# GLA projections by seven products of quarters, and kdT from the chunk's total decay, in a hybrid decoder layer on eight cores

### Which function is being tuned?

```python
# x: (4, 4096, 2048); 4 GLA heads (dk 128, dv 256), 16 sliding-window query heads of 64
def gla_mixer(q, k, v, gk, g_out, norm_w):          # chunked gated linear attention
    qc = to_chunks(q) * (dk ** -0.5)
    kc, vc, gc = to_chunks(k), to_chunks(v), to_chunks(gk)
    bc = jnp.cumsum(gc, axis=3)                     # cumulative log decay within a chunk
    def step(state, inp):
        qb, kb, vb, bb = inp
        o_inter = jnp.einsum('bhcd,bhde->bhce', qb * jnp.exp(bb), state)
        ...
        k_dec = kb * jnp.exp(b_last - bb)
        new_state = state * jnp.exp(b_last[:, :, 0, :, None]) + jnp.einsum('bhcd,bhce->bhde', k_dec, vb)
        return new_state, o_inter + o_intra
    ...
    o = o * lax.rsqrt(jnp.mean(jnp.square(o), axis=-1, keepdims=True) + RMS_EPS)
    return o * norm_w * jax.nn.silu(g_out)

def reference(...):
    proj = jnp.einsum('bsd,de->bse', x, w_in[l])
    q_g, k_g, v_g, g_g, gk_lo, q_s, k_s, v_s = jnp.split(proj, pts, axis=-1)
    gk = jax.nn.log_sigmoid(gk_lo @ w_gk2[l] + b_gk[l]) / GATE_TAU
    mix = jnp.concatenate([gla_mixer(q_g, k_g, v_g, gk, g_g, ...), swa_mixer(q_s, k_s, v_s, sinks)]) @ w_out[l]
    x = layer_norm(ALPHA * x + mix)
    x = layer_norm(ALPHA * x + jnp.square(jax.nn.relu(x @ w_up[l])) @ w_down[l])
    return x
```

### What was edited?

The four projections of a head become two products by quarters. For k and q together the weight [K; Q] (each 2048 x 128) is a 2 x 2 matrix of quarters over the halves of the model dimension, x is one over the halves of the dimension and of the tokens, and seven products of 8 matmuls (m1 to m7) with sums of quarters take the place of eight; for v and g the same with 256 columns, each product in two PSUM banks. VectorE builds four sums of x once a pass (`tsum`; `t_three` overwrites a quarter of x, which GpSimd loads again behind the last head, `xback`, before `sproj` of the second group); GpSimd builds k_one, k_three, g_one, g_three and VectorE k_two, k_four, g_two, g_four for each head, partly in place in the ring slot. Part sums shared by two outputs are copied out by ScalarE (`kcopy`, `gcopy`), and VectorE adds them (`kadd`, `gadd`, `v_d`). kdT is k times exp(c/16), times the total decay eC of its chunk (four instructions of 128 columns a half), where ScalarE made a second exponential by four instructions before. The sigmoid (`sigma`, `silu`) is done in pairs, half of it behind the start of the next head. Chunk units are woven at half a unit for each product, where it was one for each projection, and PSUM banks are given out by age, skipping those in which a sum is still open. `sigma`, `silu`, `kexp` and `kout` draw no woven units.

```diff
 def gla_order(hd):
-    o = [("kproj", hd, 0), ("kproj", hd, 1), ("qproj", hd, 0), ("qproj", hd, 1)]
-    return o + [("vproj", hd, tq) for tq in range(4)] + [("gproj", hd, tq) for tq in range(4)]
+    o = [("kq", hd, "m1")] + ([("sigma", hd - 1, 1)] if hd else [])
+    o += [("kq", hd, "m2"), ("kq", hd, "m5")] + ([("silu", hd - 1, 2), ("silu", hd - 1, 3)] if hd else [])
+    o += [("kexp", hd, 0), ("kout", hd, 0), ("kq", hd, "m6"), ("kexp", hd, 1), ("kq", hd, "m3"), ("kout", hd, 1), ("kq", hd, "m7")]
+    o += [("vg", hd, "m1", 0), ("kq", hd, "m4"), ("vg", hd, "m2", 0), ("vg", hd, "m1", 1), ("vg", hd, "m2", 1), ("vg", hd, "m5", 0), ("vg", hd, "m5", 1),
+          ("vg", hd, "m6", 0), ("vg", hd, "m3", 0), ("vg", hd, "m6", 1), ("vg", hd, "m3", 1), ("vg", hd, "m7", 0), ("vg", hd, "m7", 1),
+          ("sigma", hd, 0), ("vg", hd, "m4", 0), ("silu", hd, 0), ("silu", hd, 1), ("vg", hd, "m4", 1)]
+    return o
...
+    at = [i for i, unit in enumerate(o) if unit[0] == "sproj"]
+    for i, what in ((7, "three"), (6, "four"), (5, "two"), (4, "one")):
+        o.insert(at[i] + 1, ("tsum", what))
...
-    o += weave(gla_order(0), (b0, 0.75))
-    o += weave(gla_order(1), (b0, 0.4), (g0, 1.0)) + list(g0)
-    o += weave(gla_order(2), (b0, 0.3), (g1, 1.0)) + list(g1) + list(b0)
-    o += weave(gla_order(3), (g2, 1.0)) + list(g2)
+    o += weave(gla_order(0), (b0, 0.4))
+    o += weave(gla_order(1), (b0, 0.25), (g0, 0.5))
+    o += weave(gla_order(2), (b0, 0.2), (g1, 0.5)) + list(b0)
+    o += weave(gla_order(3), (g2, 0.5)) + [("sigma", 3, 1), ("silu", 3, 2), ("silu", 3, 3)]
...
-                i = uses[0] % 8
+                i = next(i for i in oldest if i not in going_on) if oldest else uses[0] % 8
...
+                if g == 1 and half == 1 and c == 0:
+                    h.wait_ge(*at("xback", p))
...
-            def kproj(p, hd, half):
-                if half == 0:
-                    h.wait_ge(*ring_at(("wkq", p, hd)))
-                w = slot(("wkq", p, hd), 128)
-                bk = bank(("kproj", p, hd, half), ("kdT", p, hd, half))
-                full(chain16(bk[:, :], lambda kc: w[:, kc, :], lambda kc: XV[p][:, kc, half * 512:(half + 1) * 512]), "kproj", p, hd, half)
...
+            def over(key, before, *emptied):
+
+                i = place[before]
+                for event in held[i]:
+                    h.wait_ge(*at(*event))
+                held[i] = emptied
+                seat[key], place[key] = ps[i], i
+                return ps[i]
...
+            def kq(p, hd, m):
+
+                name = ("wkq", p, hd)
+                key = ("kq", p, hd, m)
+                if (hd, m) == (0, "m1"):
+                    oldest.extend((uses[0] + i) % 8 for i in range(8))
+                if m == "m1":
+                    h.wait_ge(*ring_at(name))
+                    bk, left, right = bank(key, ("kcopy", p, hd, m)), wquarter(name, 0, 0), xquarter(p, 0, 0)
+                    going_on.add(place[key])
+                elif m == "m2":
+                    bk, left, right = bank(key, ("kadd", p, hd, 0)), wquarter(name, 0, 1), xquarter(p, 1, 0)
+                elif m == "m5":
+                    h.wait_ge(*at("k_one", p, hd))
+                    if hd == 0:
+                        h.wait_ge(*at("t_one", p))
+                    bk, left, right = bank(key, ("kcopy", p, hd, m)), k_one, t_one
+                    going_on.add(place[key])
+                elif m == "m6":
+                    h.wait_ge(*at("k_two", p, hd))
+                    if hd == 0:
+                        h.wait_ge(*at("t_two", p))
+                    bk, left, right = over(key, ("kq", p, hd, "m1"), ("kcopy", p, hd, m)), wquarter(name, 0, 0), t_two
+                elif m == "m3":
+                    h.wait_ge(*at("k_four", p, hd))
+                    bk, left, right = over(key, ("kq", p, hd, "m5"), ("kadd", p, hd, 1)), wquarter(name, 0, 1), xquarter(p, 1, 1)
+                    close(place[key])
+                elif m == "m7":
+                    h.wait_ge(*at("k_three", p, hd))
+                    if hd == 0:
+                        h.wait_ge(*at("t_three", p))
+                    bk, left, right = over(key, ("kq", p, hd, "m6"), ("kadd", p, hd, 3)), wquarter(name, 1, 0), xquarter(p, 0, 1)
+                else:
+                    if hd == 0:
+                        h.wait_ge(*at("t_four", p))
+                    bk, left, right = over(key, ("kq", p, hd, "m7"), ("qtT", p, hd, 0)), wquarter(name, 1, 1), t_four(p)
+                    close(place[key])
+                for kc in range(8):
+                    ins = h.matmul(bk[:, :], lhsT=left[:, kc * 128:(kc + 1) * 128], rhs=right[:, kc, :], start=kc == 0 and m in ("m1", "m2", "m5"), stop=kc == 7, skip_group_check=m != "m2")
+                full(ins, *key)
...
+            def vg(p, hd, m, i):
+
+                key = ("vg", p, hd, m, i)
+                if m == "m1":
+                    if i == 0:
+                        h.wait_ge(*ring_at(("wv", p, hd)))
+                    bk, left, right = bank(key, ("gcopy", p, hd, m, i)), xquarter(p, 0, 0), gquarter(("wv", p, hd), 0)
+                    going_on.add(place[key])
+                elif m == "m2":
+                    bk, left, right = bank(key, ("v_d", p, hd, i)), xquarter(p, 1, 0), gquarter(("wv", p, hd), 1)
+                elif m == "m5":
+                    h.wait_ge(*at("g_one", p, hd))
+                    bk, left, right = bank(key, ("gcopy", p, hd, m, i)), t_one, g_one(p, hd)
+                    going_on.add(place[key])
+                elif m == "m6":
+                    h.wait_ge(*at("g_two", p, hd))
+                    bk, left, right = over(key, ("vg", p, hd, "m1", i), ("gcopy", p, hd, m, i)), t_two, gquarter(("wv", p, hd), 0)
...
                 for j in range(2):
...
+                    t = 2 * i + j
+                    for kc in range(8):
+                        ins = h.matmul(bk[:, j * 256:(j + 1) * 256], lhsT=left[:, kc, t * 128:(t + 1) * 128], rhs=right[:, kc * 256:(kc + 1) * 256], start=kc == 0 and (m == "m2" or j == 0 and m in ("m1", "m5")), stop=kc == 7, skip_group_check=m != "m2")
+                full(ins, *key)
...
+            def expo(p, hd, i, half, scale, name):
+                if hd:
+                    h.wait_ge(*at("gw_d", p, hd - 1, i))
+                done(act(tmpf[i], c_f[:, hd, half * 512:(half + 1) * 512], AF.Exp, scale=scale), name, p, hd, half)
...
+            def kq(p, hd, m):
+                def copy(out):
+                    h.wait_ge(*at("ps", "kq", p, hd, m))
+                    done(h.copy(out, seat["kq", p, hd, m][:, :]), "kcopy", p, hd, m)
+
+                if m == "m1":
+                    if hd == 0:
+                        h.wait_ge(*at("vstok0", p))
+                        h.wait_ge(*at("vstok1", p))
+                    else:
+                        h.wait_ge(*at("v_d", p, hd - 1, 2))
+                    copy(cs_of(p, hd, 0))
+                elif m == "m5":
+                    if hd:
+                        h.wait_ge(*at("silu", p, hd - 1, 0))
+                    copy(c22_of(p, hd, 0))
+                elif m == "m6":
+                    if hd:
+                        h.wait_ge(*at("v_d", p, hd - 1, 3))
+                    copy(cs_of(p, hd, 1))
+                elif m == "m3":
+                    expo(p, hd, 2, 0, -1.0 / 16.0, "qshrink")
...
+            def tsum(p, what):
+                if what == "one":
+                    h.wait_ge(*at("xown0", p))
+                    h.wait_ge(*at("xown1", p))
+                    if p == 1:
+                        h.wait_ge(*at("y2", 0, 0))
+                    done(tt(t_one, xquarter(p, 0, 1), xquarter(p, 0, 0), ALU.subtract), "t_one", p)
+                elif what == "two":
+                    if p == 1:
+                        h.wait_ge(*at("y4", 0, 0))
+                    h.wait_ge(*at("t_one", p))
+                    done(tt(t_two, xquarter(p, 1, 1), t_one, ALU.subtract), "t_two", p)
+                elif what == "four":
+                    h.wait_ge(*at("t_two", p))
+                    done(tt(t_four(p), xquarter(p, 1, 0), t_two, ALU.subtract), "t_four", p)
+                else:
+                    done(tt(xquarter(p, 0, 1), xquarter(p, 1, 1), xquarter(p, 0, 1), ALU.subtract), "t_three", p)
+
+            def kout(p, hd, half):
+
                 if p == 1 and hd < 2 and half == 0:
                     h.wait_ge(*at("y5", 0, 0))
+                cs = cs_of(p, hd, half)
                 h.wait_ge(*at("kgrow", p, hd, half))
-                h.wait_ge(*at("ps", "kproj", p, hd, half))
-                done(tt(ktT[hd % 2][:, hs], bk[:, :], tmpf[half], ALU.mult), "ktT", p, hd, half)
-                h.wait_ge(*at("kshrink", p, hd, half))
+                h.wait_ge(*at("kadd", p, hd, half))
+                done(tt(ktT[hd % 2][:, half * 512:(half + 1) * 512], cs, tmpf[half], ALU.mult), "ktT", p, hd, half)
                 if hd:
                     h.wait_ge(*at(f"kdtok{half}", p, hd - 1))
```

(220 more changed lines are left out.)

96 lines of the change are left out of this document (32 added, 64 removed).

### What did one profiled run look like?

How to read it: one execution, slowest core, us unless ns; L and a number is a source line. 1 busy time by engine, 2 the same in 40 slices (tenths; PEclk the granted TensorE clock), 3 DMA queues, 4 the chain that set the end, 5 groups by cost and what they waited for, 6 DMA issues and landing times.

```text
span 2605.0 us, 38072 instructions; the slowest of 8 cores (2594.6 to 2605.0 us)
## 1 busy us (share of the span) xinstructions
PE 2526.3 (97%) x13456; PEld 1256.7 (48%) x13456; DVE 1461.3 (56%) x1732; ACT 780.8 (30%) x1533; POOL 306.3 (12%) x288
## 2 busy tenths in 40 slices
PE   6999999999999999999998999999999999999997
PEld 3545666344444444444443677344444444444443
DVE  3544453576564554554579444575565465465478
ACT  2324554333303303303303555433311401401400
POOL 2100000000130120220220000000022022021020
PEclk9999999999999999999999999999999999999998
DMA  9785445744455456366389644742755455456463
GB/s 143 109 127 81 78 83 126 143 120 91 88 113 115 80 117 116 76 122 116 70 151 190 128 82 81 157 140 52 146 97 130 82 97 130 84 95 129 90 121 129
DMA packets 85893, 288.10 MB, mean 111 GB/s; under 512 B 34384, under 2 KB 53456, under 8 KB 54352
## 3 DMA queue, kind: packets, MB, share of 16 engines
q0 software_dynamic: 46464, 211.34, 47.2%
q1 hardware_dynamic: 39248, 74.34, 9.3%
HBM read 467.08 MB, written 23.07 MB: 188 GB/s over the span
## 4 chain that ended last, share of the span: by engine, by line
PE 88%; DVE 4%; issue 3%; ACT 3%; DMA 2%; DVEq 0%; POOL 0%; ACTq 0%; POOLq 0%; SPq 0%
PE psum L426 28%; PE psum L764 27%; PE psum L683 27%; PE psum L491 2%; ACT spare L822 2%; DVE racc L1080 1%; DMA wring<-w_kv 1%; DMA rexu<-w_gate 1%; DVE rext L1077 1%; PE psum L659 1%; DMA xreg<-rexu 1%; PE psum L619 1%; ACT rext L822 0%; DVE racc L1077 0%; PE psum L447 0%
## 5 line engine op out<-in xcount | busy, mean ns | idle before, releaser
L426 PE MATMUL psum<-xreg,wring 128*128 128x512 bf16 x1792 | 405.3, 384 | 9.9 <-DMA wring<-w_kv 5.6
L426 PE MATMUL psum<-wring,xreg 128*128 128x256 bf16 (+1 forms) x2592 | 350.4, 294 | 1.9 <-DVE rexu L1080 1.9
L1077 DVE TENSOR_TENSOR racc<-racc,psum 128x1024 f32<-128x1024 f32 (+1 forms) x210 | 235.0, 1134 | 174.7 <-PE psum L764 167.5
L683 PE MATMUL psum<-xreg,wring 128*128 128x512 bf16 x1392 | 319.4, 379 | 0.8 <-ACT misc L822 0.8
L764 PE MATMUL psum<-wring,xreg 128*128 128x512 bf16 x1408 | 308.6, 379 | 0.0
L426 PEld LDWEIGHTS psum<-wring,xreg 128*128 128x128 bf16 x2592 | 250.3, 98 | 93.4 <-issue 15.1
L426 PEld LDWEIGHTS psum<-xreg,wring 128*128 128x128 bf16 x1792 | 174.6, 99 | 220.0 <-issue 27.1
L764 PEld LDWEIGHTS psum<-wring,xreg 128*128 128x128 bf16 x1408 | 137.8, 98 | 166.1
L683 PEld LDWEIGHTS psum<-xreg,wring 128*128 128x128 bf16 x1392 | 136.1, 98 | 165.3 <-issue 1.3
L1031 ACT COPY misc<-psum 128x512 f32<-128x512 f32 x58 | 33.9, 585 | 605.5 <-PE psum L683 605.4
L683 PE MATMUL psum<-rext,spare 128*128 128x512 bf16 x928 | 209.8, 379 | 0.7 <-DVE spare L1077 0.7
(11 more groups left out here) (154 smaller groups left out, 2877.1 us busy)
## 6 DMA issues: line engine op xcount, KB each, us to landing
wring<-w_up POOLq DMA_DIRECT2D x64, 1024.0 KB, 9.5
wring<-w_down POOLq DMA_DIRECT2D x60, 1024.0 KB, 8.4
wring<-w_gla POOLq DMA_DIRECT2D x26, 1024.0 KB, 9.3
racc<-x_own SPq DMA_DIRECT2D x16, 1024.0 KB, 14.1
y<-racc SPq DMA_DIRECT2D x15, 1024.0 KB, 15.1
rext<-r_saved SPq DMA_DIRECT2D x12, 1024.0 KB, 7.2
xreg<-xT_prev POOLq DMA_DIRECT2D x16, 512.0 KB, 24.6
xreg<-xT_own POOLq DMA_DIRECT2D x16, 512.0 KB, 18.9
```

The source lines that it names most:

```text
L426: ins = h.matmul(out, lhsT=lhs(kc), rhs=rhs(kc), start=kc == 0, stop=kc == 15)
L683: ins = h.matmul(bk[:, :], lhsT=left[:, kc * 128:(kc + 1) * 128], rhs=right[:, kc, :], start=kc == 0 and before is None, stop=kc == 7, ski ...
L1077: return h.tensor_tensor(out, in0, in1, op)
```

### How fast was the old version?

| | |
|---|---|
| time, median of 3 runs | 2602.42 us (2601.34 to 2602.76) |
| profiled execution: own time / span | 2606.53 us / 2605.0 us |
| spans of the 8 cores | 2594.6 to 2605.0 us |
| granted TensorE clock, 8 cores | 0.991 to 0.995 |
| PE busy | 2526.3 us (97%) |
| DVE busy | 1461.3 us (56%) |
| ACT busy | 780.8 us (30%) |
| POOL busy | 306.3 us (12%) |
| DMA moved | 288.10 MB, mean 111 GB/s |

### What did the forecast say?

TensorE was taken to set the pace where the change acts. From 41.5 us saved, 10 us of waits, 8 us at pass starts and 2.5 us for the reload were subtracted, leaving 21 us: 2581 us, range 2562 to 2602.

### What happened to the run time?

Slower: a run takes 3.4% more time than it did.

The changed kernel takes 2689.43 us (median), the kernel before 2601.88 us: a ratio of 1.0336, 95% interval 1.0316 to 1.0356. It is 87 us slower, where 21 us faster was forecast.

What follows compares the result with a forecast made beforehand.

Steps and rivals of the forecast that it cites:

- TensorE sets the pace and the dropped matmuls are worth 41.5 us: TensorE, all heads: it hardly waits, so dropped matmuls save 5.2 us a head, 41.5 us over eight heads in two passes.
- GpSimd's 18 us of sums a head fit beside VectorE's work: GpSimd in each head: six pieces of sums at 3.04 us, 18 us, fit in a head of some 45 us.
- The price used for GpSimd, 3.04 us: GpSimd's sums in each head: each of six pieces of 1024-column size was priced at 3.04 us.
- VectorE gets about 12 us a head: VectorE in each head: added sums, PSUM adds and small operations take about 12 us, beside roughly half its time busy before.
- The mean of 1.02 us that was used: VectorE's sums in each head: each of six sums of 1024-column size was priced at 1.02 us.
- 1 to 1.5 us of waits a head: In each head, k_two, k_four and bank-freeing adds stand behind VectorE's waiting operations: 1 to 1.5 us a head, 10 us.
- 4 us at the start of each pass for the four sums of x: Pass starts: four 4096-column sums, about 4.1 us each, stand ahead of k_two; some 4 us a pass, 8 us.
- 1 to 2 us a pass for the reload of x: The reload of x may cost 1 to 2 us a pass where TensorE already stalls; 2.5 us in the sum.
- The other side, 2608 us if VectorE's queue and the banks held open stall TensorE over 5 us in every head: Strongest opposing case, every head: VectorE's queue and open banks stall TensorE over 5 us, giving 2608 us; chance of slower 0.09.

### Why was the prediction wrong?

The kernel became 87 us slower (2601.9 to 2689.4 us), where a gain of 21 us was forecast, with 2562 to 2602 us as the range.

**The main cause.** GpSimd's sums for the quarter products keep VectorE from its operations that read two SBUF tensors, for as long as GpSimd's instruction runs. In the heads from the second on, GpSimd forms g_one and g_three, 4.1 to 4.3 us each, mostly while VectorE still has mask products or SiLU products to do ahead of k_two. The mask products took up to 4.4 us in place of 0.42 us, k_two came late, and TensorE stood 6 to 8.4 us before its fourth k-q product in five of these six heads. In the first head of the second pass the held operations were two sums of x (5.95 and 5.53 us in place of 2.28), and TensorE stood 12.2 us. All waits for the ring slot of k_two and k_four come to 57 us. With all but 64 of the columns of GpSimd's sums left out the kernel took 2621.9 us, 67.5 us less. With the sums still short, but as much work of GpSimd on data that no engine needs in the heads put behind them, it took 2678.4 us again; so for 56 of the 67.5 us it is the holding, not a late result. With all sums moved to VectorE, the engine that was late, it took 2637.0 us.

The sign can be told from the operands. While GpSimd added, VectorE's products with both inputs in SBUF took 4.3 to 4.5 us (bf16 and f32 alike, 0.42 and 0.68 us else), but an add with one input in PSUM, at 232.04 us in the first head, kept its 0.68 us between k_two (4.54 us) and k_four (3.93 us). The Trainium skill, "SBUF — State Buffer", section "SBUF: two separate sides", states an exclusive lock on a pair of ports that VectorE (in some modes, or with two SBUF inputs) and GpSimd share, held for a whole instruction. The traces here agree: the operations held had two SBUF inputs, and each lasted about as long as one instruction of GpSimd (4.52 us beside 4.06 us).

**Point by point.**

- *TensorE sets the pace and the dropped matmuls are worth 41.5 us.* The count was right: 320 matmuls fewer. TensorE's busy time fell by 18.2 us only. Of the other 23 us, 13 us lie in ten k-q products behind waits, which took 2.4 to 3.6 us in place of 1.89 us. They ran at the lower clock: behind the wait of 8.35 us the granted clock was 0.50 (1.2 GHz), and eight matmuls of 512 columns took 3.57 us, ahead of it 1.00 (2.4 GHz) and 1.89 us. That the clock accounts for the remaining 10 us too was not measured apart.
- *GpSimd's 18 us of sums a head fit beside VectorE's work.* This is the step that failed. The two engines' times were judged side by side as if independent. They add up where VectorE has two-SBUF operations to do, and VectorE's order is fixed, so everything behind a held one, k_two and k_four too, is held with it. The amount was even less than forecast: GpSimd's busy time rose by 108.9 us, 13.6 us a head. The trace before had the sign, in the MLP: VectorE's sum of 4096 columns took 2.28 us with GpSimd idle (701.36) or begun just ahead of GpSimd's sums (707.86), and 4.21 us while GpSimd ran them. The price used for GpSimd, 3.04 us, already held such waits: a sum of 1024 columns took 2.14 us at 248.81 us in the changed kernel, where VectorE left it alone, and 3.5 us here (14.12 us for four):

```profile
708.34 14.12 POOL L1540 TENSOR_TENSOR wring<-wring 128x1024 bf16<-128x1024 bf16 x4 [7.91 <-DMA wring<-w_down]
```

```profile
701.36 2.28 DVE L1077 TENSOR_TENSOR spare<-wring 128x4096 bf16<-128x4096 bf16 x1
...
707.86 2.28 DVE L1077 TENSOR_TENSOR rext<-rext,xreg 128x4096 bf16<-128x4096 bf16 x1
710.06 4.21 DVE L1077 TENSOR_TENSOR misc<-wring,spare 128x4096 bf16<-128x4096 bf16 x1
```

- *VectorE gets about 12 us a head.* The pieces were priced too high: a sum of 1024 columns takes 0.69 us when nothing holds it, one of 2048 columns 1.22 us, one of 4096 2.28 us. The mean of 1.02 us that was used was one over two forms, 58 sums of 1024 columns at 0.69 us and 15 of 4096 at 2.29 us. VectorE's busy time did rise by 157.8 us, 19.7 us a head, but by only 83.4 us, 10.4 us a head, once GpSimd's sums were short. VectorE's added amount alone was not the main obstacle: with the four sums of GpSimd on top of it the kernel was 52 us faster than the changed one.
- *1 to 1.5 us of waits a head.* Measured: 74.0 us in eight heads for the k-q products alone, 19.3 us of it at the starts of the two passes (next point), which leaves 6.8 us a head; 20.6 us in all once GpSimd's sums were short.
- *4 us at the start of each pass for the four sums of x.* A sum of x took 2.28 us where nothing held it, not 4.1 us. The waits measured for the first k-q products are 3.4 and 1.3 us in the first pass, 2.4 and 12.2 us in the second. GpSimd's sums run there too, and in the second pass they hold two of the sums of x; with them short one wait of 6.1 us for the ring slot is left in the whole kernel, at that place.
- *1 to 2 us a pass for the reload of x.* Mis-sized by a factor of seven (18 us for 2.5 us). The term counted a wait for x itself; TensorE hardly waited for that. Instead VectorE's gated product, which must not overwrite its buffer before a transpose has read it, waited some 11 us in each pass, where in the kernel before it waited 3.5 us, once; the mask products stood behind it, and behind those TensorE's scores, for 11 us in each pass in place of 2.8 and 0.8 us. Without the reload the gated product waited 1.6 us, once, and the kernel took 2671.7 us, 18 us less in two passes. How much of the delay is the 1 MB of the reload itself, and how much the loads of weights queued behind it, was not taken apart.
- *The other side, 2608 us if VectorE's queue and the banks held open stall TensorE over 5 us in every head.* The prediction's own terms give 2609 to 2611 us for 5 us a head. The direction and the waiting engine were named, but as a matter of VectorE's own amount and order, with a chance of 0.09, and neither GpSimd's part in it nor the clock was. The time was 81 us beyond it.

**Where the rest of the gain is.** With both causes taken away (short sums and no reload) the kernel took 2605.2 us, level with the kernel before (ratio 1.001, 0.9998 to 1.0022). So the 41 us of dropped matmuls are still eaten up. All waits of TensorE in that run's profile add up to 92 us, against 59 us in the kernel before, so 33 us of it are waits. TensorE waited 12.0 us for the chunk's state copies (2.4 us in the kernel before) and 9.8 us, over eight heads, for an add that must end before the last k-q product may sum onto its bank, beside one wait of 6.2 us for the ring slot. The add has 16 matmuls of 256 columns, 1.75 us, as its slack. That these waits come from the order of the units or from banks held open was not shown; a different order, or banks held for less long, was not tried, and what makes up the rest stays open.

### What carries over to other kernels?

Before work goes to GpSimd because it is idle, look at what VectorE does at that moment: in this kernel its operations with two SBUF inputs stopped for the whole of a GpSimd instruction (4.5 us in place of 0.7 us), and an add with an input in PSUM did not. Place GpSimd's sums where VectorE has PSUM work or none, which was not tried here, or give them to VectorE, where a bf16 sum of 2048 columns took 1.2 us against 4.1 us. When a product scheme drops a part of the matmuls, compare the saving (here 5.2 us a head) with the slack that the sums of operands and the reads of banks have between products of 1.7 us: one late sum cost 6 to 12 us here, more than a head's saving, and the matmuls behind it ran at the lower clock.

### What did the runs show of the hardware?

- Between two GpSimd instructions just one held operation of VectorE got through in these stretches: four operations of 2.19 us each on GpSimd stretched VectorE's products to 2.38, 2.19 and 2.38 us, and two of 4.06 us stretched them to 4.52 and 4.35 us. So smaller instructions of GpSimd let more of VectorE's through in the same time; with pieces of g of half the size, and the sums themselves short, 56 of 67.5 us were still lost.
- The reload of 1 MB on GpSimd's queue, with the weight loads behind it, delayed transposes that SyncE's queue issues and that have no use for it: they landed 10.2 us after their issue with it and 5.9 us without it (medians over some 55 us around the place), and VectorE's wait for one of them was 11.2 us against 1.6 us.
